# Three temporary weight slots, two late slots opened stage by stage, and a new order around the decay minimum

### Which function is being tuned?

```python
h = rms_norm(x, norm1_g)
[gdn q|k|v, z, a, b, sb q|k|v, mem q, gates] = h @ w_in
# A: gated DeltaNet: causal depthwise conv (4 taps) + SiLU on q, k, v; L2-normed q, k; chunks of 64
gc = cumsum(g); decay = exp(where(causal, gc[:, None] - gc[None, :], -inf))
lower = where(strict, (k * beta) @ k.T * decay, 0)
t_inv = triangular_solve(eye + lower, eye)
# ... then a recurrence over 8 chunks, gated RMSNorm of the output
# B: stick-breaking attention, strictly causal, RMS-normed q and k, 4 heads of 128
# C: softmax cross-attention from the tokens into rms_norm(mem) @ w_mem_kv
x += (sum_i sigmoid(gate_i) * (branch_i @ w_br_i)) @ w_o
x += relu(rms_norm(x, norm2_g) @ w_up) ** 2 @ w_down      # w_up: 1024 x 4096
```

### What does the change do?

Slots become records with a place, the piece count at which they come free, the signal that tells it, and the last piece that may read them. The five slots in `mixers` get other rows and signals of their own: three still wait for the last stick-breaking output, one (rows 10 to 14, the stick-breaking keys) waits for the scores, one (rows 18 to 22, memory keys and values) for the memory output. Three temporary slots are new: rows 10 to 14 and 4 to 8 of `mixers` until the first piece of the last round of `sbk`, rows 4 to 8 of `slab_G` until `solve_rows`. A unit takes the slot that is free first among those that hold until its last piece.

In the order of steps, `q_scale` moves up one piece; the minimum, subtraction and exponential of the decays (now a step `gdn_min`) go behind the last piece of `gdnv`; `gdn_bb` goes behind two pieces of `sbk`, and the first `gdn_lower` behind four; VectorE's own-row work becomes a step `own_rows` that waits for ScalarE's pair factors, where ScalarE waited for the own rows before; TensorE's `solve_rows` also waits for the own rows.

```diff
...
     step("conv_taps", 0)
     dense(6)
     step("conv_taps", 2)
-    dense(3)
+    dense(2)
+    step("q_scale")
+    dense(1)
     step("silu", 0)
-    step("q_scale")
     dense(4)
     step("gdn_gram", 0)
     step("gdn_gram", 1)
...
     dense(2)
     step("gdn_gc")
     dense_to("gdnv")
-    step("gdn_bb")
+    step("gdn_min")
 
 
     pieces = {name: iter([plan.pieces[n] for n in plan.pieces_of(name)])
...
         for name in names:
             place_piece(next(pieces[name]))
 
-    fill("sbk")
+    fill("sbk", "sbk")
+    step("gdn_bb")
+    fill("sbk", "sbk")
     step("gdn_lower", 0)
     step("gdn_lower", 1)
     step("block_parts")
-    fill("sbk", "sbk", "sbk", "sbk", "sbk")
+    fill("sbk")
     step("own_gram")
-    fill("sbk", "sbk")
+    step("own_rows")
+    fill("sbk", "sbk", "sbk")
     step("solve_rows")
     fill("sbk", "sbk")
     step("mem_scores")
...
             w_lo = early.enter_context(nc.sbuf_tensor("w_lo", [P, SPLIT, HALF], F32R))
         LATE = (2 * KT * SEQ + 2 * SPLIT * HALF) // UNIT
         late_ring = sb("late_ring", [P, LATE, UNIT])
-        MIXED = MIXER_ROWS * UW // UNIT
         SERIES_ROWS = [0, 4, 14]
-        SLOTS = RING + LATE + MIXED + len(SERIES_ROWS)
-        slot_ap = [ring[:, i, :] for i in range(RING)] + [late_ring[:, i, :] for i in range(LATE)] + \
-            [mixers[:, i * UNIT:(i + 1) * UNIT] for i in range(MIXED)] + \
-            [slab_G[:, r:r + UNIT // UW, :].rearrange("p a n -> p (a n)") for r in SERIES_ROWS]
+        flat = lambda rows: rows.rearrange("p a n -> p (a n)")
+        passed_on = lambda *path: sum(st[0] == "dense" for st in TIMELINE[:TIMELINE.index(path)])
+        values_done = [n + 1 for n in plan.pieces_of("sbv")][TT - 1::TT]
+        keys_out = plan.pieces_of("sbk")[-TT]
+        slots = []
+
+        def slot(ap, free=0, after=None, until=len(PIECES), signal=None):
+
+            slots.append(dict(ap=ap, free=free, after=after, until=until, signal=len(slots) if signal is None else signal))
+
+        for i in range(RING):
+            slot(ring[:, i, :])
+        for i in range(LATE):
+            n = values_done[min(i, len(values_done) - 1)]
+            slot(late_ring[:, i, :], n, ("piece_done", n))
+        for r in (0, 4, 14):
+            slot(flat(rows_of(r, r + 4)), passed_on("sb_out", H - 1) + 1, ("o_sb", 1))
+        slot(flat(rows_of(10, 14)), passed_on("sb_scores") + 1, ("sb_scored", 2))
+        slot(flat(rows_of(18, 22)), passed_on("mem_out") + 1, ("o_mem", 1))
+        for r in SERIES_ROWS:
+            slot(flat(slab_G[:, r:r + 4, :]), passed_on("inv_Z", 0) + 1, ("inv_Z", 2))
+        n_signals = len(slots)
+        slot(flat(rows_of(10, 14)), passed_on("norm", MT, N_NORM) + 1, ("norm_ss", N_NORM), keys_out, RING + LATE)
+        slot(flat(slab_G[:, 4:8, :]), passed_on("norm_rows") + 1, ("norm_diag", 1), passed_on("solve_rows"), RING + LATE + 1)
+        slot(flat(rows_of(4, 8)), passed_on("memk_T", MT - 1) + 1, ("head_ready", MT), keys_out, RING + LATE + 2)
 
         dense_banks = [ctx.enter_context(nc.psum_tensor(f"dense{i}", [P, 512], F32)) for i in range(4)]
         mixer = ctx.enter_context(nc.psum_tensor("mixer", [P, 4, 512], F32))
...
 
 
 
-        values_done = [n + 1 for n in plan.pieces_of("sbv")][TT - 1::TT]
-        late_done = values_done + values_done[-1:] * (LATE - len(values_done))
-        mixers_done = sum(st[0] == "dense" for st in TIMELINE[:TIMELINE.index(("sb_out", H - 1))]) + 1
-        series_done = sum(st[0] == "dense" for st in TIMELINE[:TIMELINE.index(("inv_Z", 0))]) + 1
-        slot_free = [0] * RING + late_done + [mixers_done] * MIXED + [series_done] * len(SERIES_ROWS)
-        slot_after = [None] * RING + [("piece_done", n) for n in late_done] + [("o_sb", 1)] * MIXED + \
-            [("inv_Z", 2)] * len(SERIES_ROWS)
-        loads_of = [0] * SLOTS
+        loads_of = [0] * n_signals
         for u, unit in enumerate(UNITS):
-            s = min(range(SLOTS), key=lambda i: (slot_free[i], i))
-            unit["slot"], unit["after"] = s, slot_after[s]
-            slot_free[s] = unit["done"]
-            slot_after[s] = ("low", unit["split"]) if "split" in unit else ("piece_done", unit["done"])
-            loads_of[s] += 1
-            unit["landed"] = 16 * loads_of[s]
+            i, place = min(((i, v) for i, v in enumerate(slots) if unit["done"] <= v["until"]), key=lambda v: (v[1]["free"], v[0]))
+            unit["slot"], unit["after"] = i, place["after"]
+            place["free"] = unit["done"]
+            place["after"] = ("low", unit["split"]) if "split" in unit else ("piece_done", unit["done"])
+            loads_of[place["signal"]] += 1
+            unit["landed"] = 16 * loads_of[place["signal"]]
         slot_of = [unit["slot"] for unit in UNITS]
 
         def ab_columns(half):
...
                     pe.wait_ge(S["block_high"], 1)
                     pe.wait_ge(S["blocks_ready"], 3)
                     pe.wait_ge(S["g_pair_factors"], 1)
+                    pe.wait_ge(S["g_own_rows"], 1)
                     pe.wait_ge(S["spread_made"], len(spread))
                     for n in range(BLOCK // 2):
                         if n >= 4:
...
                     act.wait_ge(S["q_silu"], 1)
                     act.activation(q_sq, q_y[:, :, :], ACT.Square).then_inc(S["q_made"], 1)
                 elif what == "own_gram":
-                    act.wait_ge(S["g_own_rows"], 1)
+                    act.wait_ge(S["own_gram"], 1)
                     for x in range(2):
                         act.activation(gl[:, x::2, :], pa[x][:, 256:256 + TH].rearrange("p (t h) -> p t h", h=H), ACT.Exp)
                         ins = act.activation(pair_factors[:, :, x::2, :],
...
                     act.wait_ge(S["mem_oT"], 1)
                     act.activation(o_T["mem"][:, :, :], att[1][:, 0:QW].rearrange("p (h t) -> p h t", h=H), ACT.Copy)\
                        .then_inc(S["o_mem"], 1)
-                elif what == "gdn_gc":
+                elif what == "gdn_min":
                     for k in range(2):
                         act.wait_ge(S["g_sub"], k + 1)
                         act.activation(g_E[:, half_tiles(k), :], g_E[:, half_tiles(k), :], ACT.Exp).then_inc(S["g_decay"], 1)
...
                     dve.wait_ge(S["mem_exp"], 2)
                     link(dve.reciprocal(inv_total, total))
                     dve.tensor_tensor(mem_probs, mem_probs, per_head(inv_total, N_MEM), ALU.mult).then_inc(S["mem_prob"], 1)
-                elif what == "gdn_gc":
+                elif what == "gdn_min":
 
                     for k in range(2):
                         n = half_tiles(k)
...
                                            ALU.mult))
                     dve.reduce_sum(blocks[:, n, :], g_blk[:, n, :].rearrange("p n (b c) -> p n c b", c=BLOCK), axis=AX.X)\
                        .then_inc(S["blocks_ready"], 1)
-                elif what == "own_gram":
+                elif what == "own_rows":
                     r = half_rows(1)
                     dve.memset(g_kd[TT - 1][r, :, CHUNK:], 0.0)
                     for h in range(H):
...
                         ins = dve.scalar_tensor_tensor(out=own_rows[:, h, :], in0=g_E[r, n, :], scalar=rk[r, n:n + 1],
                                                        in1=m_inc[r, :], op0=ALU.mult, op1=ALU.mult)
                     link(ins)
-                    dve.wait_ge(S["own_gram"], 1)
+                    dve.wait_ge(S["g_pair_factors"], 1)
                     dve.tensor_tensor(own_rows, own_rows, pa[0][r, 0:H * CHUNK].rearrange("p (h c) -> p h c", c=CHUNK), ALU.mult)\
                        .then_inc(S["g_own_rows"], 1)
                 elif what == "block_parts":
```

More of the change, by code:

```diff
@@ L480, in unit_ap @@
             cols_n = UNITS[u]["cols"]
-            return slot_ap[slot_of[u]][:, 0:cols_n].rearrange("p (t n) -> p t n", t=kts)
+            return slots[slot_of[u]]["ap"][:, 0:cols_n].rearrange("p (t n) -> p t n", t=kts)
         names = """high low piece_done first_half_landed params_landed ident_landed consts_landed x_own_landed stored
@@ L496, in hybrid_layer_core @@
         n_landed = [ctx.enter_context(nc.semaphore(f"norm_source_landed{i}")) for i in range(N_NORM)]
-        landed = [ctx.enter_context(nc.semaphore(f"landed{i}")) for i in range(SLOTS)]
+        signals = [ctx.enter_context(nc.semaphore(f"landed{i}")) for i in range(n_signals)]
+        landed = [signals[v["signal"]] for v in slots]
         bank_free = [ctx.enter_context(nc.semaphore(f"bank_free{i}")) for i in range(6)]
@@ L608, in load @@
                     sp.wait_ge(S[signal], value)
-                sp.dma_start(slot_ap[s][:, 0:unit["cols"]], stream[u, :, 0:unit["cols"]]).then_inc(landed[s], 16)
+                sp.dma_start(slots[s]["ap"][:, 0:unit["cols"]], stream[u, :, 0:unit["cols"]]).then_inc(landed[s], 16)
             def load_half(c, signal):
-                sp.dma_start(slot_ap[0][:, c], stream[0, :, c]).then_inc(signal, 16)
```

(5 more changed lines are left out.)

### What did one profiled run look like?

One profiled execution on the slowest core, in us unless ns is written; L12 is line 12 of the kernel. 1 busy time (PEld: TensorE's weight loads), 2 busy tenths in 40 slices (PEclk: granted clock), 3 DMA queues, 4 the chain that ended last, 5 costly groups with the idle time before them and its releaser, 6 DMA issues.

```text
span 367.7 us, 4821 instructions; the slowest of 8 cores (359.8 to 367.7 us)
## 1 busy us (share of the span) xinstructions
PE 321.4 (87%) x1952; PEld 198.6 (54%) x1952; DVE 166.1 (45%) x380; ACT 114.1 (31%) x219; POOL 12.5 (3%) x11
## 2 busy tenths in 40 slices
PE   6699799959989969699999999999868999976664
PEld 6487558715548748495667777984422333312211
DVE  0676483040795978747457481366651110100100
ACT  1869436230424024233535764310010010100000
POOL 0000000200000041100000002000000000000000
PEclk9999899969999998979999999999999999999999
DMA  7999623098588302007297365509999999999992
GB/s 208 297 321 307 224 73 114 5 300 275 219 286 285 118 0 72 42 2 240 102 316 257 115 236 203 250 2 303 314 335 348 341 342 351 343 345 344 325 381 72
DMA packets 12582, 82.87 MB, mean 225 GB/s; under 512 B 1552, under 2 KB 1680, under 8 KB 3216
## 3 DMA queue, kind: packets, MB, share of 16 engines
q1 hardware_dynamic: 12560, 82.57, 66.5%
HBM read 82.30 MB, written 0.26 MB: 225 GB/s over the span
## 4 chain that ended last, share of the span: by engine, by line
PE 55%; DMA 22%; DVE 11%; ACT 8%; issue 3%; DVEq 0%; ACTq 0%
DMA late_ring<-in_stream 9%; PE dense L753 9%; DMA slab_G<-in_stream 9%; PE dense L674 7%; PE dense L676 6%; PE dense L675 6%; PE mixer L753 6%; DMA ring<-in_stream 4%; PE mixer L769 3%; ACT w_hi L1112 3%; PE mixer L722 2%; DVE w_lo L1432 2%; PE mixer L951 2%; ACT mixers L1173 2%; PE mixer L783 1%
## 5 line engine op out<-in xcount | busy, mean ns | idle before, releaser
L1432 DVE SCALAR_TENSOR_TENSOR w_lo<-ring,small,w_hi 128x512 fp32r<-128x512 f32 x48 | 33.9, 749 | 57.1 <-ACT w_hi L1112 57.0
L674 PE MATMUL dense<-hT,w_hi 128*128 128x512 f32 x96 | 41.0, 427 | 3.7 <-DVE mixers L1361 2.9
L675 PE MATMUL dense<-hT,w_hi 128*128 128x512 f32 x96 | 38.3, 399 | 0.0
L676 PE MATMUL dense<-hT,w_lo 128*128 128x512 f32 x96 | 38.3, 399 | 0.0
L753 PE MATMUL mixer<-ring,h_own 128*64 128x512 f32 (+1 forms) x128 | 28.6, 578 | 6.4 <-DMA ring<-in_stream 6.4
L1112 ACT ACTIVATE w_hi<-ring,small 128x512 fp32r<-128x512 f32 x48 | 32.0, 719 | 6.6 <-PE dense L676 6.2
L674 PEld LDWEIGHTS dense<-hT,w_hi 128*128 128x128 f32 x96 | 18.6, 194 | 14.5 <-issue 7.4
L676 PEld LDWEIGHTS dense<-hT,w_lo 128*128 128x128 f32 x96 | 18.6, 193 | 4.2
L675 PEld LDWEIGHTS dense<-hT,w_hi 128*128 128x128 f32 x96 | 18.7, 195 | 3.9 <-issue 0.5
L753 PEld LDWEIGHTS mixer<-ring,h_own 128*64 128x64 f32 x128 | 8.4, 141 | 21.3 <-issue 12.4
L674 PE MATMUL dense<-w_hi,memT 128*128 128x512 f32 x32 | 13.8, 432 | 6.0 <-DVE w_lo L1432 6.0
(11 more groups left out here) (289 smaller groups left out, 512.0 us busy)
## 6 DMA issues: line engine op xcount, KB each, us to landing
ring<-in_stream SPq DMA_DIRECT2D x39, 1024.0 KB, 7.5
late_ring<-in_stream SPq DMA_DIRECT2D x18, 1024.0 KB, 30.0
mixers<-in_stream SPq DMA_DIRECT2D x10, 1024.0 KB, 22.0
slab_G<-in_stream SPq DMA_DIRECT2D x6, 1024.0 KB, 28.5
slab_G<-in_x SPq DMA_DIRECT2D x4, 512.0 KB, 15.5
ring<-in_stream SPq DMA_DIRECT2D x3, 512.0 KB, 9.5
slab_G<-in_mem SPq DMA_DIRECT2D x2, 512.0 KB, 6.4
const<-in_consts SPq DMA_DIRECT2D x1, 584.0 KB, 19.7
```

The lines of the kernel that those rows point to most:

```text
L674: pe.matmul(dst, lhs[0], rhs[0], start=first, stop=False)
L675: pe.matmul(dst, lhs[0], rhs[1], start=False, stop=False)
L676: return pe.matmul(dst, lhs[1], rhs[0], start=False, stop=last)
L1432: ins = dve.scalar_tensor_tensor(out=low[:, c], in0=raw[:, c], scalar=gain_of(h["stage"])[:, h["k0"] + k:h["k0"] + k + 1], in1=high[:, c]. ...
```

### What were the times without the change?

| what | value |
|---|---|
| time, median of 3 runs | 371.17 us (370.75 to 371.23) |
| the profiled execution's own time | 369.55 us |
| its span, slowest core (all cores) | 367.7 us (359.8 to 367.7) |
| TensorE busy | 321.4 us, 87% |
| VectorE busy | 166.1 us, 45% |
| ScalarE busy | 114.1 us, 31% |
| DMA | 82.87 MB, mean 225 GB/s |

### Faster or slower?

The kernel now needs 4.0% less time.

The changed kernel takes 356.0 us (median of 4 runs) where the kernel before, beside it, took 370.96 us: 0.9595 of its time, 95% interval 0.9551 to 0.9639, so 15 us less. The profiled execution took 355.03 us, with a span of 353.2 us on its slowest core (348.8 to 353.2 us over the eight). In some executions of nearly every kernel here, the one of 387.94 us among these four included, the cores of one die, or of both, had a lower granted clock than the rest and took longer.

What follows compares the result with a forecast made beforehand. TensorE and its late operands bound the kernel until about 250 us, then the weight stream; 6.1 (tail) + 7.5 (front stops) = 13.6 us, less 2 for the next limit, gives 11.6 us: 359.5 us, range 354.5 to 366.5.

Steps and rivals of the forecast that it cites:

- the mechanism of the slots: Weight queue before the tail: two of five slots open at earlier stages; three temporary slots land own queries' weights earlier.
- The first stop of TensorE: In front, TensorE's 5.17 us wait for the weights of the own queries; about 4.5 us counted as won.
- the two stops in the middle: TensorE's stops at the values' banks (2.91 us) and ahead of the row products (3.39 us); about 2 and 1 us won.
- A deduction of 2 us: In the tail: 2 us expected to be kept by TensorE's own work and the merge chain near 270 us.
- Tail: Saturated weight stream at the end: two more 1,024 KB units in before the stop, 2.10 MB / 345 GB/s = 6.1 us off.
- The stop at the values' banks: TensorE waits 2.91 us in front because the emptying stands behind the minimum; about 2 us counted as won.
- the stop ahead of the row products: TensorE's 3.39 us stop in front, for the own-row work and the pair factors; about 1 us counted as won.
- moving the front forward moved the end: The front's 7.5 us: all later work moves up with the stops won, the 246.20 us point too.

### Why was the prediction right, and where it missed?

The forecast was 359.5 us, 11.6 us less than before, in a range of 354.5 to 366.5; the time is 356.0 us, 15 us less. The direction and the mechanism of the slots were right; two steps of the sum were not. The first stop of TensorE was priced at less than its idle time where it costs more, and the two stops in the middle, forecast at 3 us together, gave 2.0, with one of the two growing instead of shrinking. A deduction of 2 us had nothing measured behind it. The first error and the deduction made the forecast too long, the middle stops made it about 1 us too short, so the total shows a little less than what was wrong.

**The main cause of the outcome is that the stream of weights gets room at two places: three temporary slots end TensorE's stops for landings near 75 and 105 us, and two late slots let two more units in ahead of the saturated tail.** Without the three temporary slots the kernel took 360.49 us instead of 356.0, 0.9784 of before instead of 0.9595; by the longest span of a die, averaged, those slots are worth 7.0 to 7.8 us. With the two late slots opened only by the last stick-breaking output, like the other three over the mixers' operands, the kernel was slower by 5.3 to 6.2 us in the same measure. The new order of steps alone, without any of the slots, brought 2.6 us, and taking it out of the changed kernel cost 1.6.

- *Tail, forecast 6.1 us (two units of 1.05 MB at 345 GB/s).* Measured 5.3 to 6.2 us of time, and 6.6 us in the stretch behind the last stick-breaking output. Right. It could be read beforehand because the tail shows a DMA share of 1.00 and TensorE has 11 idle us in it: what is moved ahead of the tail comes off the end at the stream's rate.
- *The stop of 5.17 us for a landing, forecast at 4.5 us won.* This is the term that was mis-sized: it is worth 7.0 to 7.8 us. The stop costs more than its idle time. (The forecast calls it the stop for the own queries' weights; the row is a product of the memory gate's, right behind the own queries.) Before, core 7, the slowest, began the gate's first eight products at 70.78 us and its next ones, with 24 context products between, at 87.88, 17.10 us later; in the changed kernel the same work, on its slowest core, 2, takes from 71.45 to 80.72, 9.27 us. Of the 7.83 us between them 5.17 are the stop. In the 3.6 us behind the stop the granted clock was 0.50, the lower of its two levels (1.2 GHz), and the second eight gate products took 3.68 us instead of 1.89: 1.8 us more. Another 0.7 us is the context products behind them, the first of which took 0.63 us apiece instead of 0.39. A second stop of 1.20 us at 106 us went as well. The Trainium skill, page "TensorE: Matmul & The Clock Gate", section "Part 1: The HAM clock gate (the "warmup" mystery)", has the array at half rate when it has been idle; the rows agree. So the forecast deducted from a stop where it had to add to it.
- *The slowest core.* The metric is the slowest of eight cores, and before, one core of each pair (0 and 1, 2 and 3, and so on) was 3.7 to 9.8 us behind the other in each of 14 executions with all eight cores at full clock. In that first stop they waited 2.9 to 3.8 us in one core and 4.5 to 5.2 in the other, and only the latter had the second stop. With the temporary slots no core waits there, and in three such executions of the changed kernel the two of a pair end 0.7 to 4.3 us apart. The forecast had taken core 7, the worst, and so had the right stop, but didn't say why it was the worst. The first gram products of a pair were 2.9 to 4.9 us apart before; the rest of the distance opened later, and no run isolates where.
- *The stop at the values' banks, forecast 2 us of 2.91, and the stop ahead of the row products, forecast 1 us won of its 3.39.* The first is gone. The second has the wrong sign: it grew to 4.89 us. The step that failed was to take each stop as a thing of its own. VectorE is busy for most of the time between TensorE's grams and the row products (23.1 us of the 28 in 108 to 136 us), and TensorE has to wait for the end of that chain. Let TensorE pass the banks 2.9 us earlier, and half of it is waited for at the end of the chain: the two stops were 2.91 + 3.39 = 6.30 us in core 7, where the products behind the first ran slow (0.63 us apiece instead of 0.39), and in core 6, where they didn't, 2.90 + 4.17 us and 0.48 between them, 7.55 in all; now it is 4.89 us and twice 0.25 before it, 5.39 in all. The stretch from the first gram to the first row product, 36.7 us in both cores before, takes 34.7 us in every core after: 2.0 us won. It isn't the new wait for the own rows that lengthened the second stop: with the old waits of the own rows put back it was 5.32 us.
- *The deduction of 2 us for a next limit in the tail, TensorE's own work and the merge chain.* No such limit showed: the tail after runs at 340 GB/s with a DMA share of 1.00, as before, and TensorE still waits 9.1 us for landings in it (4.3 + 2.5 + 2.3). The stream is still the limit. Something else took about 1 us: from the last stick-breaking output to the first store took 110.7 us without the temporary slots, and 111.7 and 111.9 us in two kernels with them on the same chip.

As forecast, moving the front forward moved the end: the last stick-breaking output sets when most of the tail's slots open, and it came 7.4 us earlier in the median core and 10.6 us in the slowest.

### What carries over to other kernels?

Where the end of a kernel is a saturated stream and the stream stands still just before it, each megabyte of space that can be lent earlier is worth its transfer time; look for buffers whose last reader is long done but which wait for a common signal. Price a stop of TensorE by its idle time and by the slow products behind it, both read from the rows, and don't deduct from it. Where several stops hang on one chain of VectorE's, price them together: what is saved at the first is partly waited for at the last.

### What did the runs show of the hardware?

**Two cores of a pair get unequal rates when both miss at once.** In the kernel before, while TensorE stood for the same unit, core 6 drew 415 GB/s and core 7, its pair, 275 GB/s. The other pairs show the same: 398 and 271 (cores 1 and 0), 352 and 274 (2 and 3), 410 and 287 (4 and 5). In windows (us, busy us and instructions of TensorE, weight loads, VectorE, ScalarE and GpSimd, granted clock, DMA share, GB/s), core 6 first, core 7 second:

```profile
71.70:74.60 2.90, 0.00 (x0) 0.00 (x0) 0.00 (x0) 2.90 (x6) 0.00 (x0) 0.88 0.99 415
```

```profile
72.80:77.80 5.00, 0.00 (x0) 0.00 (x0) 2.11 (x6) 2.85 (x6) 0.00 (x0) 0.84 0.90 275
77.90:81.50 3.60, 3.60 (x9) 0.76 (x9) 2.17 (x9) 0.83 (x2) 0.00 (x0) 0.50 0.95 284
```

The longer wait fell on one core of each pair, and which one it was changed: cores 0, 3, 5 and 7 in this trace, cores 0, 2, 5 and 6 in that of the kernel before with the new order alone. The Trainium skill, page "HBM Reference", section "Specifications (TRN2)", has the two cores of a domain share its bandwidth. That this sharing is what splits them fits the pattern, but no run here isolates it. The last of those rows also shows the clock of 0.50 behind the stop.

**VectorE's instructions take longer beside GpSimd's, but not all of them.** In the kernel before, while GpSimd ran its two products of 128x1024 (from 124.43 to 128.65 us on core 2), VectorE's products with both inputs in SBUF took 1.80 and 1.57 us, and the one with an input in PSUM 0.68, all of the same size (0.69 us in the changed kernel, away from GpSimd's):

```profile
125.09 1.80 DVE L1617 TENSOR_TENSOR slab_G<-slab_G,small 128x512 f32<-128x512 f32 x1
126.81 0.68 DVE L1614 TENSOR_TENSOR slab_G<-mixer,small 128x512 f32<-128x512 f32 x1
127.63 1.57 DVE L1617 TENSOR_TENSOR slab_G<-slab_G,small 128x512 f32<-128x512 f32 x1
```

The new order doesn't free VectorE of that; it moves it. Now, in the changed kernel on core 2, two weight splits fall into GpSimd's stretch and take 3.99 us instead of 1.41, while the products after them take 0.69:

```profile
118.73 3.99 DVE L1451 SCALAR_TENSOR_TENSOR w_lo<-mixers,small,w_hi 128x512 fp32r<-128x512 f32 x2 [0.86 <-ACT w_hi L1131]
```

The Trainium skill, page "GPSIMD Engine Reference", section "1. Specifications", says that GpSimd's SBUF interfaces are shared with VectorE and that instructions with two SBUF inputs contend; these rows agree. No run here took GpSimd's products away, so what they cost the kernel stays open.
